# Group norm root through logarithm and exponential, row norms as two VectorE passes, scatters and loads emitted elsewhere, in a two-layer mixer and expert trunk

## The diff under test

The group norm's root and reciprocal (`Sqrt` on ScalarE, then `reciprocal` on VectorE) become `Ln` and then `Exp` with scale -0.5, both on ScalarE. A row norm no longer ends in a ScalarE pass and two passes for gain and bias: it is (x - mean) * gain and then (.. * rstd) + bias, two VectorE passes. The ring of row norm buffers grows from four to eight. The small parameter loads of layer 0 are issued by SyncE instead of ScalarE, and the part of the parameter work that follows the convolution's weights is held to 42 us of the build-time model in layer 0. Blocks 6 and 7 are still routed together, but their scatters are emitted once the logits of block 8 are emitted, by a thread of their own. In the norms at the end only the first two tiles take their statistics on VectorE, the other 14 on ScalarE.

```diff
--- before.py
+++ after.py
@@ -409,7 +409,7 @@
         lg_t = sb("lg", (128, 12, NE), F32)
         rsc = sb("rsc", (128, 16 * 96), F32)
         lnq = Ring([(sb("lnst%d" % q, (128, 12), F32), sb("lnmv%d" % q, (128, 2), F32), sb("lnr%d" % q, (128, 2), F32))
-                    for q in range(4)])
+                    for q in range(8)])
         vq = Ring([(sb("vst%d" % q, (128, 4, 6), F32), sb("vmv%d" % q, (128, 4, 2), F32), sb("vr%d" % q, (128, 4), F32))
                    for q in range(2)])
         gseg = sb("gseg", (NSEG, 128, 2), F32)
@@ -485,7 +485,7 @@
                          dur=0.24 if in_.dtype == F32 else 0.13)
 
         tset = [None]
-        SETS = {AF.Gelu_apprx_tanh: "g", AF.Tanh: "g", AF.Sqrt: "q", AF.Exp: "e", AF.Silu: "s"}
+        SETS = {AF.Gelu_apprx_tanh: "g", AF.Tanh: "g", AF.Ln: "e", AF.Exp: "e", AF.Silu: "s"}
 
         def act(out, in_, func, bias=None, scale=None):
             kw = {}
@@ -633,7 +633,7 @@
             bcb = sA.alloc((128, 512), F32)
             bs_row = sA.alloc((1, 4, 128), F32)
             pc = P["pcol"]
-            q = "act" if l == 0 else "sp"
+            q = "sp"
             for (r0, src) in ((0, b_in_d), (16, cb_d), (20, gg_d), (24, gb_d), (28, vg_d)):
                 n = 16 if r0 == 0 else 4
                 dma(q, stA[r0:r0 + n, :], src[l].rearrange("(r p) -> r p", p=128), nbytes=8192, group=("stA", l))
@@ -661,6 +661,8 @@
             tsc("dve", pc[:, 36:40], pc[:, 12:16], 0.5, None, ALU.mult)
             tsc("dve", pc[:, 40:48], pc[:, 20:28], 0.5, None, ALU.mult)
             done(("cwc", l))
+            if l == 0:
+                yield 42.0
             yield
             S.add("pool", lambda e, w=wsp: e.affine_select(out=w[:, :, :], in_=w[:, :, :], pattern=[[0, 4], [-1, 128]],
                                                            compare_op=ALU.is_ge, fill=0.0, base=0, channel_multiplier=1),
@@ -791,24 +793,15 @@
             yield
             poolpow(r[:, 0:1], mv[:, 1:2], 1)
             yield
-            tsc("dve", r[:, 1:2], mv[:, 0:1], r[:, 0:1], -1.0, ALU.mult, ALU.mult)
-            yield
-            if split:
-                for c in range(2):
-                    act(xt[:, c * 512:c * 512 + 512], xt[:, c * 512:c * 512 + 512], AF.Identity, bias=r[:, 1:2], scale=r[:, 0:1])
-                lnq.put(q, T1())
-                for c in range(2):
-                    v = slice(c * 512, c * 512 + 512)
-                    tt("dve", xt[:, v], xt[:, v], g_bc[:, v], ALU.mult)
-                    tt("dve", xt[:, v], xt[:, v], b_bc[:, v], ALU.add)
-                return
-            act(xt, xt, AF.Identity, bias=r[:, 1:2], scale=r[:, 0:1])
+            for c in range(2 if split else 1):
+                v = slice(c * 512, c * 512 + 512) if split else slice(0, D)
+                stt(xt[:, v], xt[:, v], mv[:, 0:1], g_bc[:, v], ALU.subtract, ALU.mult)
+                if not split:
+                    yield
+                stt(xt[:, v], xt[:, v], r[:, 0:1], b_bc[:, v], ALU.mult, ALU.add)
             lnq.put(q, T1())
-            yield
-            tt("pool" if S.free["pool"] + 1.4 < S.free["dve"] and not tail else "dve", xt, xt, g_bc, ALU.mult)
-            yield
-            tt("dve", xt, xt, b_bc, ALU.add)
-            yield
+            if not split:
+                yield
 
         def bc3(a2, k):
             return a2.unsqueeze(2).to_broadcast([128, a2.shape[1], k])
@@ -1042,10 +1035,10 @@
                 yield
                 sd = yield from sdR.get()
                 pv2 = ps[:, b2, :].rearrange("p (a b) -> p a b", a=2)[:, :, 0:n]
-                act(sd[:, :, 0:n], pv2, AF.Sqrt, bias=epst[:, 0:1])
+                act(sd[:, :, 0:n], pv2, AF.Ln, bias=epst[:, 0:1])
                 banks.put(b2, T1())
                 yield
-                recip(sd[:, :, 0:n], sd[:, :, 0:n])
+                act(sd[:, :, 0:n], sd[:, :, 0:n], AF.Exp, scale=-0.5)
                 yield
                 for q in range(2):
                     cc = 2 * pr + q
@@ -1262,20 +1255,29 @@
             def r_thread():
                 if l == 0:
                     yield W("fills")
-                for bs in ((0,), (1, 2), (3, 4, 5), (6, 7), (8,)):
-                    if bs[0] not in full:
-                        continue
+                def route_group(bs):
                     tiles = [(b2, j) for b2 in bs for j in range(blocks[b2][1])]
                     for (b2, j) in tiles:
                         yield W(("lg", l, b2, j))
                     yield from route_block(l, bs[0], len(tiles), bs[-1] == nblk - 1)
                     for b2 in bs:
                         done(("routed", l, b2))
+                    if bs[-1] == nblk - 2:
+                        for j in range(blocks[nblk - 1][1]):
+                            yield W(("lg", l, nblk - 1, j))
                     for (b2, j) in tiles:
                         for h in range(2):
                             gscat[l].append(iscatter(gd[l], idxs_a[l][:, 2 * b2 + j, h:h + 1],
                                                      gab_a[l][:, 2 * b2 + j, h, :], fills, 1 << 13))
+                    done(("gs", l, bs[0]))
                     yield
+                for bs in ((0,), (1, 2), (3, 4, 5)):
+                    if bs[0] in full:
+                        yield from route_group(bs)
+                RUN.spawn(route_group((6, 7)))
+                yield W(("routed", l, 7))
+                yield from route_group((8,))
+                yield W(("gs", l, 6))
                 red(flagf[:, :], cnt_a[l][:, :], ALU.max)
                 tsc("dve", flag_a[l][:, :], flagf[:, :], float(CAP), None, ALU.is_gt)
                 done(("routing", l))
@@ -1567,7 +1569,7 @@
                 dma("sp" if j == 0 else "act", xt, x1d[i * 128:(i + 1) * 128, :],
                     after=[d for g in range(4) for d in y_adds[l][g][-NJ:]], nbytes=1 << 19)
                 yield
-                if i % 2:
+                if i <= 2:
                     yield from ln_tile(xt, l2g_bc, l2b_bc, EPS / ALPHA ** 2, tail=1)
                 else:
                     yield from ln_tile(xt, l2g_bc, l2b_bc, EPS / ALPHA ** 2, tail=2)
```

## What the kernel has to compute

```python
for l in range(DEPTH):                      # DEPTH = 2, x is (2, 8192, 1024) float32
    mix = hybrid_mixer(x, ...)
    x = layer_norm(DEEPNORM_ALPHA * x + mix, ln1_g[l], ln1_b[l])
    ffn = grouped_moe(x, ...)
    x = layer_norm(DEEPNORM_ALPHA * x + ffn, ln2_g[l], ln2_b[l])

def _normalize(x):
    xf = x.astype(jnp.float32)
    mu = jnp.mean(xf, axis=-1, keepdims=True)
    var = jnp.mean(jnp.square(xf - mu), axis=-1, keepdims=True)
    return (xf - mu) * lax.rsqrt(var + LN_EPS)

def hybrid_mixer(x, ...):
    z = jnp.einsum('bsd,df->bsf', x, w_in) + b_in     # 1024 -> 2048
    u, v, a, g = jnp.split(z, 4, axis=-1)
    y_a = gmlp_spatial_gating(jax.nn.gelu(u), jax.nn.gelu(v), ...)   # 128 x 128 mixing in chunks
    y_b = conformer_conv(a, g, ...)    # a*sigmoid(g), causal conv of width 31, group norm, swish
    y = jnp.concatenate([y_a, y_b], axis=-1)
    return jnp.einsum('bsf,fd->bsd', y, w_out) + b_out
# grouped_moe: 16 SwiGLU experts of width 512 in 4 groups; each token picks one group by the sum
# of its top-2 scores, and its top-2 experts in it, gated by the renormalised softmax scores
```

## Where the time went without the edit

| | before |
|---|---|
| median of 3 runs | 1855.0 us (1853.92 to 1858.31) |
| profiled execution: its time, its span | 1856.32 us, 1854.8 us (core 1, the slowest) |
| spans of the eight cores | 1812.7 to 1854.8 us |
| busy: PE, VectorE, ScalarE, GpSimd | 1382.6, 931.4, 659.8, 668.3 us |
| chain that ended last | PE 44%, DMA 23%, DVE 12%, issue 12%, POOL 4%, ACT 3% |
| granted TensorE clock, mean of core 1 | 0.867 of full speed |

### Profiler output for the unedited kernel

One profiled execution on the slowest core, in us unless ns is written; L12 is line 12 of the kernel. 1 busy time (PEld: TensorE's weight loads), 2 busy tenths in 40 slices (PEclk: granted clock), 3 DMA queues, 4 the chain that ended last, 5 costly groups with the idle time before them and its releaser, 6 DMA issues.

```text
span 1854.8 us, 29952 instructions; the slowest of 8 cores (1812.7 to 1854.8 us)
## 1 busy us (share of the span) xinstructions
PE 1382.6 (75%) x9662; PEld 933.0 (50%) x9662; DVE 931.4 (50%) x2029; ACT 659.8 (36%) x940; POOL 668.3 (36%) x803
## 2 busy tenths in 40 slices
PE   0898697896843988988849988899772779889910
PEld 0676575573622544544427766676542435445500
DVE  5467476655743232222558778587565222223247
ACT  0354345343411322222335544454431213223334
POOL 3443225324322324434324326243613334334321
PEclk9999898988965979989969979898875889989965
DMA  8446977954872999999744687686496799999483
GB/s 147 110 83 113 163 81 126 156 96 80 159 148 63 235 251 226 209 229 201 138 134 69 109 165 75 120 166 97 71 181 126 203 207 225 227 227 195 79 263 148
DMA packets 65144, 282.82 MB, mean 152 GB/s; under 512 B 17502, under 2 KB 19030, under 8 KB 49612
## 3 DMA queue, kind: packets, MB, share of 16 engines
q0 software_dynamic: 34560, 164.11, 54.7%
q1 hardware_dynamic: 28126, 111.60, 18.5%
q10 hardware_dynamic: 2286, 5.02, 0.8%
HBM read 333.82 MB, written 135.17 MB: 253 GB/s over the span
## 4 chain that ended last, share of the span: by engine, by line
PE 44%; DMA 23%; DVE 12%; issue 12%; POOL 4%; ACT 3%; DVEq 1%; SPq 1%; another core or an unknown queue 0%; ACTq 0%; POOLq 0%
PE ps L478 40%; DMA arena<-x1b,tcol 11%; DMA x1d<-arena,tcol 4%; PE ps L484 4%; DVE arena L528 3%; DMA arena<-x1d 3%; ACT arena L501 3%; DMA arena<-x 3%; DVE arena L524 2%; DVE rsc L528 1%; DVE lnst L556 1%; DMA stB<-conv_w 1%; POOL gd L764 1%; DMA gd<-gab,idxs 1%; DVE arena L545 1%
## 5 line engine op out<-in xcount | busy, mean ns | idle before, releaser
L478 PE MATMUL ps<-arena 128*128 128x256 bf16 (+4 forms) x7412 | 1173.5, 317 | 123.4 <-DVE arena L524 38.2
L478 PEld LDWEIGHTS ps<-arena 128*128 128x128 bf16 x7412 | 720.7, 100 | 520.7 <-issue 207.4
L501 ACT ACTIVATE arena<-ps 128x384 f32<-128x384 f32 (+2 forms) x289 | 189.6, 662 | 403.6 <-PE ps L478 267.3
L758 POOL DMA_INDIRECT x1d<-arena,tcol x96 | 156.1, 1626 | 375.2 <-ACT arena L501 239.3
L528 DVE TENSOR_TENSOR arena<-arena,ps 128x384 bf16<-128x384 f32 x128 | 70.7, 554 | 275.6 <-PE ps L478 258.6
L501 ACT ACT_TABLE_LOAD x75 | 96.2, 1283 | 194.9 <-PE ps L484 67.2
L484 PE MATMUL ps<-identb,arena 128*128 128x128 bf16 x1040 | 83.0, 239 | 95.1 <-DMA arena<-x1b,tcol 47.2
L528 DVE TENSOR_TENSOR arena<-arena,lnp 128x1024 f32<-128x1024 f32 (+1 forms) x119 | 138.5, 1182 | 26.9 <-ACT arena L501 19.7
L501 ACT ACTIVATE arena<-ps,gcol 128x512 f32<-128x512 f32 x122 | 82.7, 687 | 173.4 <-PE ps L478 106.0
L501 ACT ACTIVATE arena<-ps,pcol 128x256 bf16<-128x256 f32 (+4 forms) x208 | 88.5, 461 | 154.9 <-PE ps L478 138.1
L484 PEld LDWEIGHTS ps<-identb,arena 128*128 128x128 bf16 x1040 | 72.0, 107 | 111.5 <-issue 106.0
(11 more groups left out here) (129 smaller groups left out, 1106.4 us busy)
## 6 DMA issues: line engine op xcount, KB each, us to landing
arena<-wst SPq DMA_DIRECT2D x48, 1024.0 KB, 19.0
x1d<-arena SPq DMA_DIRECT2D x33, 512.0 KB, 2.6
wst<-w_gate POOLq DMA_DIRECT2D x16, 1024.0 KB
wst<-w_up POOLq DMA_DIRECT2D x16, 1024.0 KB
wst<-w_down POOLq DMA_DIRECT2D x16, 1024.0 KB
arena<-w_gate POOLq DMA_DIRECT2D x16, 1024.0 KB
arena<-w_up POOLq DMA_DIRECT2D x16, 1024.0 KB
arena<-w_down POOLq DMA_DIRECT2D x16, 1024.0 KB
```

The source lines that it names most:

```text
L478: return S.add("pe", lambda e: e.matmul(out, lhsT, rhs, start=start, stop=stop), reads=[lhsT, rhs], writes=[out], dur=d)
L501: return S.add("act", lambda e: e.activation(out=out, in_=in_, func=func, **kw), reads=[in_, bias, scale], writes=[out], dur=d)
L758: return S.add("pool", lambda e: e.indirect_dma_start(out=dst, out_offset=bass.IndirectOffsetOnAxis(ap=idx, axis=0), in_=in_, in_offset=No ...
```

## Forecast, written ahead of the run

TensorE was taken as the largest share of the mixers' chain of waits, with narrow serial chains at their ends and row norms last. Gains 12 + 16 + 8 = 36 us, taken as 30, gave 1825 us, range 1803 to 1847.

## On the chip

Run time went down by 3.1%.

The changed kernel took 1803.3 us, median of four runs (1792, 1797, 1810 and 1891 us), against 1856.7 us of the kernel before on the same chip. The ratio is 0.969, with a 95% interval of 0.960 to 0.977. Applied to the 1855.0 us of before, that is 1797 us, faster by about 58 us, where 30 us and a range of 1803 to 1847 us were forecast. Here and in all that follows the medians are taken over all executions and the ratios leave out disturbed ones, such as that of 1891 us, so a ratio is not always the quotient of two medians. The executions spread by a full per cent and the chips by two, so this document leans on ratios with their intervals and on stages averaged over the eight cores.

A forecast was written before the change was run, and what follows sets the result against it.

The forecast's parts named there:

- the term of 12 us: Mixers: VectorE's sum falls by about 110 us, of which only a tenth or so, 12 us, is credited.
- The row norms in the mixers: Row norms lose 70 ScalarE passes, 81.3 us, set against the group norm's added ScalarE work; two VectorE passes stay two.
- The scatters: 16 us forecast: Mixer ends: scatters of blocks 6 and 7, moved behind the last logits, free the last row norm; 8 us per layer.
- The tail: 8 us forecast: Last norms: four groups of 15.1 us from four buffers; eight buffers and fewer VectorE statistics save 8 us.
- Small loads: zero give or take 4 us forecast: First layer: small loads on SyncE and parameters held to 42 us; zero, give or take 4 us.
- The rival: Mixers: three table loads per group norm delay evictions; 35 us lost against 24 us gained, 1866 us; chance of slower 0.05.

## Looking back

### Why the prediction named the right side and half the gain

**Main cause.** The two norms are the whole outcome: with only these two in the kernel before (the larger ring and the new choice of tiles at the end with them), it took 1801.9 us against 1860.0 us on the same chip, ratio 0.966 (0.959 to 0.973), where the full change had 0.969 (0.960 to 0.977). TensorE stood waiting for VectorE in the mixers, and it waits less now. Up to the last router matmul of each mixer, averaged over the eight cores, its waits for VectorE came to 79.7 and 51.1 us in the kernel before and to 32.6 and 33.8 us with only the two norms changed.

**The mixers: the term of 12 us was mis-sized.** The prediction credited "only a tenth or so" of the 110 us that VectorE loses, on the ground that TensorE is already busy for 75 to 92% there. Measured, the mixers reach their last router matmul 44 and 25 us sooner, 69 us where 12 us were credited, some 11 us of it in the first by another order of the last row norm and the scatters (below). A share of busy time was taken for a bound. TensorE was busy for about 80% of either mixer, and the rest was mostly waits for one engine: VectorE ended 79.7 of 98 us of them in the first mixer and 51.1 of 93 us in the second. With the group norm alone the kernel took 1811.8 us, ratio 0.975 (0.969 to 0.982), and the waits for VectorE fell to 23.9 and 32.9 us. That a reciprocal of 3.35 us holds back what stands behind it in VectorE's in-order list is the likely way, but no single wait was followed to one, and the lists were also put in a new order.

**The row norms in the mixers were left out of the sum.** The prediction counted their 81 us of ScalarE only against new table loads, and took their two VectorE passes as equal. With the row norm alone (and its ring of eight) the mixers became 35 and 26 us shorter up to the last router matmul, and the kernel took 1815.4 us, ratio 0.973. That the ScalarE pass stood on the way from matmul to x1 in each tile is what the diff says. The larger ring was not tried alone, but it seems to bring nothing by itself: with the row norm of before put back into the changed kernel and the ring left at eight, the ratio was 0.980, no better than the 0.975 of the group norm alone with the ring of four.

**The two don't add up.** Ratios of 0.975 and 0.973 would make 0.949 together; measured was 0.966. The first mixer ends at 491, 500 and 492 us (group norm, row norm, both). One part is shared by them: with either norm alone the last row norm of the first layer no longer stands behind the scatters, which is worth some 11 us and can be had once only. For the rest, loads of x stay on the chain there, 49 us in the kernel before and 40 us with both norms, and a store of x1 comes to it with 16 us. That these are the floor is possible by the chain, but no run took them away.

**The scatters: 16 us forecast, found in one layer and lost again.** The prediction read the eight scatters of blocks 6 and 7 as standing ahead of the last row norm's power on GpSimd, and credited 8 us for each layer once they moved. For the first layer the reading was right: the power came 10.7 us after its input was ready, and with the scatters behind it TensorE waits 8.4 us for that norm instead of 19.9 us (eight-core means). But this needed no new thread for the scatters, since it came with the two norms alone. For the second layer the 8 us had no ground: in the kernel before, the power starts at 1403.75 us and the first scatter is issued at 1406.11 us.

What moved the other way is the stretch from the last router matmul to the read of the slot table, from which the experts gather their tokens. It grew from 25 to 35 us and from 28 to 44 us. In the first layer the scatters now come after that matmul (6.5 to 15.5 us, before 19 to 10 us ahead of it). In the second layer they are issued at nearly the same place as before, 7 us ahead of it, but wait in GpSimd's queue: from the first scatter's issue to its first packet it takes 30.5 us instead of 10.7 us, because the queue still moves the experts' weights. On the slowest core the last packets of the weight loads, 8192 bytes each, end at 1386.3 us, and the first 64 byte packet of a scatter starts at 1384.4 us, although the scatters were issued from 1356.9 to 1366.0 us. VectorE could write block 8's indices only at 1392.3 us, since they share a cell of the dependency tracking with those of the scatters. Giving block 8 index tiles of its own took the wait off VectorE and put 24.2 us on block 8's own scatters instead, so the stretch fell by 5 us only, to 39 us. It is not the distance to the last load alone that counts: with the group norm alone the second layer's scatters came 32 us behind it and still waited 21 us for their first packet. The Trainium skill, "DMA: Bandwidth & Descriptors", section "Two DMAs through the same engine are not ordered", says that descriptors of one queue start in order on each DMA engine. The packets here agree with that, though no run took the loads away. Why the weight loads run later relative to the mixer's end was not looked into.

With both norms and the scatters emitted by the old text, they went ahead of the last two weight loads in the second layer; the stretch was 31 us there, the mixer before it 7 us longer, and the whole gain was there all the same.

**The tail: 8 us forecast, 12 us measured, for another reason.** The prediction counted four groups of 15.1 us, one for each use of four buffers. That misread a row: 15.1 us is VectorE's one wait for the first x1 to be read back, and it is 14.9 us with eight buffers as well. With eight buffers and fewer VectorE statistics but the old row norm, the tail was 75.1 us, no shorter than the 73.7 us of before. The two-pass form shortened it to 61.6 us: it takes 16 ScalarE passes of 1.23 us out, where ScalarE, with the statistics of 14 tiles as well, was busy for 55 of the 75 us. The two-pass form with the old choice of tiles was not run.

**Small loads: zero give or take 4 us forecast, nothing gained.** With them back on ScalarE and without the hold, the kernel took 1791.6 to 1811.1 us in four executions, beside 1818.9 to 1837.5 us in the three of the changed kernel on the same chip that its ratio counts (ratios 0.966 and 0.982). The eight-core sums of the two traces differ by 3 us only. So the part costs between nothing and 2%.

**The rival** that named three table loads for each group norm did not occur: 82 loads against 75, at 1.283 us each.

**Open:** what the scatters' and the loads' new places are worth by themselves. With both norms in, the ratios were 0.969 and 0.982 with both new places (two chips), 0.966 with only the scatters' new place, 0.979 with only the loads' new place, and 0.966 with neither. The intervals overlap; what order there is in them speaks against the loads' new place, and shows nothing for or against that of the scatters.

### What to carry to other kernels

When TensorE is 75 to 92% busy, ask what ends its idle times before crediting a fraction of another engine's saving: if one engine's list ends most of them, work taken out of that list can be worth far more than a tenth of its time. Here 107 us of reciprocals, 3.35 us each, were worth 83 us in the two mixers, new order of the lists included. Parts of a change that relieve the same wait don't add up, so size them alone and together. A stage that ends sooner meets transfers that were issued at its end: look for queued loads ahead of small, urgent ones. And where lists are ordered by a model at build time, read the lists of each variant: putting a line of text back need not put the order back.

### What the runs showed of the hardware that was not expected

Small scatters wait behind large loads that the same engine issued before them. Eight scatters that cost GpSimd 0.97 us each to issue landed 26 us after the last was issued; their 64 byte packets began only as the 8192 byte packets of the loads ended, the last of which had been issued 15 us before the last scatter. Four scatters issued 36 to 39 us behind such loads landed 6.3 us after the last was issued. One reciprocal over 128 x 512 float32 took 3.35 us on VectorE. Square root and logarithm of the same size took 0.69 us each on ScalarE and the exponential 0.63 us, with seven table loads more in the whole kernel. Three executions of one kernel on one chip spread from 1792 to 1810 us.
